# Attention by pairs of heads, its last weight slab moved behind the heads, and the output scaled as it is evicted

### Which function is being tuned?

```python
kv = (h @ kv_w).reshape(bsz, s, 2, ATTN_HEADS, ATTN_HEAD_DIM)      # 16 heads of 64
q  = (h @ q_w).reshape(bsz, s, ATTN_HEADS, ATTN_HEAD_DIM)
# per head of a group: banded scores with a T5 bias
sc = jnp.where(valid, q @ k.T * 64 ** -0.5 + bias, -jnp.inf)
m = max(sc, -1); pr = jnp.exp(sc - m); den = jnp.sum(pr, -1)
o = (pr @ v) / den
lse = mean over the heads of a group of (m + jnp.log(den))
wts = jax.nn.softmax(jnp.stack(lses, -1), -1) * 3                  # three groups: 6, 5 and 5 heads
o = concatenate([outs[g] * wts[..., g]]) @ o_w
h = layer_norm(DN_ALPHA * h + o)
```

### What does the change do?

- Heads are worked in pairs. The four score products of a pair are issued as head a, head b, head a, head b (the two heads lie on rows 0 to 63 and 64 to 127), instead of both products of one head and then of the other.
- The probabilities of each pair have their own home (`pT`), instead of two buffers in turn.
- The slabs of the second K and Q halves come before the second V half, whose second unit (19) is the last entry of the list. The values products of heads 0 to 7 stay in the list; those of 8 to 15 follow it.
- The group weights are computed before unit 19 is evicted. The outputs of heads 8 to 15 are scaled as VectorE evicts them from PSUM; those of 0 to 7 are copied by ScalarE and scaled in place as before.
- The first four transposed tiles of the output stand between the values products of heads 8 to 11 and 12 to 15, the other four between the two token tiles of the first half of the out-projection. Five matmuls that only kept TensorE running (L738) are gone.
- GpSimd's low parts of the last two slabs that it splits stand behind the scaling of the residual, those of the first out-projection slab behind the first scaled output.

```diff
--- before.py
+++ after.py
@@ -215,7 +215,10 @@
         take(KD * S)
         lnst2 = take(64)
         scb = take(2 * 384).rearrange("p (b c) -> p b c", b=2)
-        pT = take(2 * 384).rearrange("p (b c) -> p b c", b=2)
+        pT_at = top[0]
+        take(3 * 768)
+        pT_homes = [pT_at, pT_at + 768] * 3 + [pT_at + 2 * 768, work]
+        pT = [arena[:, at:at + 768].rearrange("p (b c) -> p b c", b=2) for at in pT_homes]
         am = take(12 * 32).rearrange("p (a q h) -> p a q h", a=12, q=2)
         aT_high = split_arena[:, top[0]:top[0] + KD * S].rearrange("p (k s) -> p k s", k=KD)
@@ -321,7 +324,7 @@
         pre += [(J_Z + 2 * i, wide, slab(in_w, 6 + i, KD)) for i in range(4)]
         pre += [(J_OUT + 2 * i, tall, slab(out_w, i, 4)) for i in range(4)]
         mid = [(J_ATT + 2 * i, wide, slab(w, c, KD)) for i, (w, c) in enumerate((
-            (kv_w, 0), (q_w, 0), (kv_w, 2), (kv_w, 3), (kv_w, 1), (q_w, 1)))]
+            (kv_w, 0), (q_w, 0), (kv_w, 2), (kv_w, 1), (q_w, 1), (kv_w, 3)))]
         mid += [(J_ATT + 12 + 2 * i, tall, slab(o_w, i, 4)) for i in (0, 1)]
         def unit_buffer(u):
@@ -505,13 +508,13 @@
             return 5 if L == 0 else 0
-        def token_transposes(pe, src, first_bank, done, halves):
-            for k in range(KD):
+        def token_transposes(pe, src, tiles, done, halves):
+            for k in tiles:
                 if k % 4 == 0:
                     pe.wait_ge(halves, k // 4 + 1)
                 for t in range(TB):
-                    b = bank[first_bank + k // 2]
+                    b = bank[4 + k // 2]
                     c = (k % 2) * S + t * P
                     last = nc.tensor.transpose(b[:, c:c + P], src[:, t, k * P:(k + 1) * P], ident)
                 if k % 2:
@@ -943,14 +946,18 @@
                 pe.wait_ge(att["ev_a"], u // 2 + 1)
                 pe.wait_ge(att["ev_v"], (u + 1) // 2)
-            def scores(n):
-                projected(UNIT_OF_HEADS[n // 2])
-                if n >= 2:
-                    pe.wait_ge(att["prob"], n - 1)
-                b, r, k = bank[4 + n % 2], HD * (n % 2), n // 2
-                mm(b[:, 0:P], qT[r:r + HD, k, 0:P], kT[r:r + HD, k, 0:P], start=True, stop=True)
-                mm(b[:, P:P + S], qT[r:r + HD, k, P:S], kT[r:r + HD, k, :], start=True,
-                   stop=True).then_inc(att["score"], 1)
+            def scores(m):
+                projected(UNIT_OF_HEADS[m])
+                if m:
+                    pe.wait_ge(att["negmax"], 2 * m)
+                for i in range(2):
+                    r = slice(HD * i, HD * i + HD)
+                    mm(bank[4 + i][:, 0:P], qT[r, m, 0:P], kT[r, m, 0:P], start=True, stop=True)
+                for i in range(2):
+                    r = slice(HD * i, HD * i + HD)
+                    mm(bank[4 + i][:, P:P + S], qT[r, m, P:S], kT[r, m, :], start=True,
+                       stop=True).then_inc(att["score"], 1)
             def turn(n):
@@ -967,10 +974,10 @@
                 pe.wait_ge(att["ptc"], n + 1)
                 if n % 4 == 0 and n >= 8:
                     pe.wait_ge(att["oc"], n // 4 - 1)
-                b, c, n2 = bank[2 + n // 4 % 2], (n % 4) * P, n * HD
-                mm(b[:, c:c + HD], pT[:, n % 2, 0:P], v[:, 0, n2:n2 + HD], start=True, stop=True)
-                mm(b[:, c + HD:c + P], pT[:, n % 2, P:2 * P], v[:, 0, n2:n2 + HD], start=True, stop=False)
-                mm(b[:, c + HD:c + P], pT[:, n % 2, 2 * P:3 * P], v[:, 1, n2:n2 + HD], start=False,
+                b, c, n2, p = bank[2 + n // 4 % 2], (n % 4) * P, n * HD, pT[n // 2]
+                mm(b[:, c:c + HD], p[:, n % 2, 0:P], v[:, 0, n2:n2 + HD], start=True, stop=True)
+                mm(b[:, c + HD:c + P], p[:, n % 2, P:2 * P], v[:, 0, n2:n2 + HD], start=True, stop=False)
+                mm(b[:, c + HD:c + P], p[:, n % 2, 2 * P:3 * P], v[:, 1, n2:n2 + HD], start=False,
                    stop=True).then_inc(att["pv"], 1)
             for kind, n in ATT_ORDER:
@@ -979,11 +986,16 @@
                 elif kind == "scores":
                     scores(n)
                 elif kind == "turn":
-                    turn(n)
-                else:
-                    values(n)
-            keep_clock(5, 4)
-            token_transposes(pe, osb, 4, att["oT"], att["o"])
+                    turn(2 * n)
+                    turn(2 * n + 1)
+                elif kind == "values":
+                    values(2 * n)
+                    values(2 * n + 1)
+            for n in range(8, 12):
+                values(n)
+            token_transposes(pe, osb, range(4), att["oT"], att["o"])
+            for n in range(12, AH):
+                values(n)
             def o_block(k, tiles, halves=(0, 1)):
                 if k < 4:
@@ -1001,7 +1013,10 @@
                 return last
             for k in range(4):
-                o_block(k, range(TB))
+                o_block(k, (0,))
+            token_transposes(pe, osb, range(4, KD), att["oT"], att["o"])
+            for k in range(4):
+                o_block(k, (1,))
             pe.drain().then_inc(w_used, 4)
             for t in range(TB):
                 for c in range(2):
@@ -1088,6 +1103,8 @@
                 if n == 2:
                     pool.wait_ge(att["den"], 1)
                     T(am[:, 3, :, 0:3], am[:, 3, :, 0:3], am[:, 9, :, 0:3], ALU.pow).then_inc(att["root"], 1)
+                    pool.wait_ge(att["o"], 1)
+                    low_chunks(range(24, 28))
                 if n == 1:
                     low_chunks(range(3))
                 for t in range(TB):
@@ -1100,9 +1117,10 @@
                     scale_shift(2, 0, 4 * n + 2, 4)
                 if n == 1:
                     pool.wait_ge(xn_ready, TB * n + 2)
-                    low_chunks(range(3, 28))
+                    low_chunks(range(3, 20))
                     for t in range(TB):
                         scale_shift(n, t, 4 * (n + 1), 2 + t)
+                    low_chunks(range(20, 24))
         @block.scalar
         def _(act):
@@ -1363,9 +1381,9 @@
             def pt_copy(n):
                 act.wait_ge(att["pt"], n + 1)
-                if n >= 2:
-                    act.wait_ge(att["pv"], n - 1)
-                A(pT[:, n % 2, :], bank[6 + n % 2][:, 0:384], ACT.Copy).then_inc(att["ptc"], 1)
+                if n in (4, 6, 8, 10):
+                    act.wait_ge(att["pv"], n - 2)
+                A(pT[n // 2][:, n % 2, :], bank[6 + n % 2][:, 0:384], ACT.Copy).then_inc(att["ptc"], 1)
             def o_copy(n):
@@ -1380,15 +1398,16 @@
                         projected(n)
                     high_chunks(CHUNKS_AFTER.get(n, 0))
                 elif kind == "scores":
-                    probabilities(n)
+                    probabilities(2 * n)
+                    probabilities(2 * n + 1)
                 elif kind == "turn":
-                    pt_copy(n)
-                elif kind == "values" and n % 4 == 3:
-                    if n == AH - 1:
-                        act.wait_ge(att["lse"], 1)
-                        A(am[:, 6, :, 0:3], am[:, 6, :, 0:3], ACT.Exp).then_inc(att["wexp"], 1)
-                    o_copy(n)
+                    pt_copy(2 * n)
+                    pt_copy(2 * n + 1)
+                elif kind == "values" and n % 2:
+                    o_copy(2 * n + 1)
+                elif kind == "weights":
+                    act.wait_ge(att["lse"], 1)
+                    A(am[:, 6, :, 0:3], am[:, 6, :, 0:3], ACT.Exp).then_inc(att["wexp"], 1)
             load_ln(2)
             load_ln(3)
             high_chunks(4)
@@ -1859,7 +1878,7 @@
                               ).then_inc(att["ev_v"], 1)
             def logits(n):
-                dve.wait_ge(att["score"], n + 1)
+                dve.wait_ge(att["score"], n - n % 2 + 2)
                 if n >= 2:
                     dve.wait_ge(att["pt"], n - 1)
                 s = scb[:, n % 2, :]
@@ -1875,52 +1894,67 @@
             for i, (a, n) in enumerate(AGROUPS):
                 V.memset(am[:, 9, :, i:i + 1], 1.0 / n)
             fold_bias(1)
+            def product(out, a, b):
+                return V.tensor_tensor(out, a, b, ALU.mult)
+            def group_weights():
...
+                dve.wait_ge(att["oc"], 2)
+                o4 = osb[:, :, 0:512].rearrange("p t (r c) -> p t r c", r=AH // 2)
+                product(o4, o4, am[:, 8, :, 0:8].unsqueeze(3).to_broadcast([P, TB, AH // 2, HD])
+                        ).then_inc(att["o"], 1)
+            def scaled_heads(n):
+                dve.wait_ge(att["pv"], n + 4)
+                return product(osb[:, :, n * HD:(n + 4) * HD].rearrange("p t (j c) -> p j t c", j=4),
+                               bank[2 + n // 4 % 2][:, :].rearrange("p (j t c) -> p j t c", j=4, t=TB),
+                               am[:, 8, :, n:n + 4].rearrange("p t j -> p j t").unsqueeze(3).to_broadcast([P, 4, TB, HD]))
             dve.wait_ge(tb_in, 64)
             for kind, n in ATT_ORDER:
```

(94 more changed lines are left out.)

### What does the profiler show before the change?

How to read it: one execution, slowest core, us unless ns; L and a number is a source line. 1 busy time by engine, 2 the same in 40 slices (tenths; PEclk the granted TensorE clock), 3 DMA queues, 4 the chain that set the end, 5 groups by cost and what they waited for, 6 DMA issues and landing times.

```text
span 1235.2 us, 17589 instructions
## 1 busy us (share of the span) xinstructions
PE 1197.6 (97%) x6520; PEld 706.8 (57%) x6520; DVE 460.2 (37%) x892; ACT 337.0 (27%) x574; POOL 214.0 (17%) x111
## 2 busy tenths in 40 slices
PE   8999999999999999999999899999999999999995
PEld 6997777544544555544444587876444545544442
DVE  3776774632222222223222434556222222222234
ACT  5578962211111111111111444421111111111110
POOL 2366874100000000000000675601000000000000
PEclk9999999999999999999999999999999999999998
DMA  9723447999999999999999543269999999999991
GB/s 371 270 103 137 171 167 308 376 410 428 428 428 429 428 429 427 413 423 431 427 430 426 226 148 126 97 264 394 378 430 427 429 428 429 427 419 426 428 426 70
DMA packets 34534, 427.09 MB, mean 346 GB/s; under 512 B 3664, under 2 KB 5872, under 8 KB 8000
## 3 DMA queue, kind: packets, MB, share of 16 engines
q1 hardware_dynamic: 32064, 416.12, 81.1%
q10 hardware_dynamic: 2240, 9.66, 2.1%
q0 software_dynamic: 192, 0.79, 0.4%
HBM read 424.69 MB, written 1.87 MB: 345 GB/s over the span
## 4 chain that ended last, share of the span: by engine, by line
PE 89%; DVE 7%; ACT 2%; issue 1%; POOL 0%; ACTq 0%; DVEq 0%
PE bank L780 33%; PE bank L842 17%; PE bank L763 9%; PE bank L936 4%; PE bank L688 3%; PE bank L552 3%; PE bank L827 3%; PE bank L828 2%; PE bank L934 2%; PE bank L998 2%; DVE arena L1491 1%; DVE arena L1539 1%; PE bank L669 1%; PE bank L813 1%; PE bank L738 1%
## 5 line engine op out<-in xcount | busy, mean ns | idle before, releaser
L780 PE MATMUL bank<-ring,arena 128*64 128x512 f32 x928 | 410.1, 594 | 0.0
L489 POOL TENSOR_TENSOR split_ring<-ring,split_ring 128x1024 fp32r<-128x1024 f32 x56 | 138.8, 2504 | 501.6 <-ACT split_ring L482 500.5
L842 PE MATMUL bank<-reach_down,arena 128*64 (+1 forms) x464 | 206.0, 595 | 2.1 <-DVE arena L1697 2.1
L842 PE MATMUL bank<-ring,arena 128*64 128x512 f32 x464 | 205.8, 595 | 0.0
L780 PE MATMUL bank<-reach_gate,arena 128*64 (+1 forms) x464 | 205.7, 593 | 0.0
L780 PE MATMUL bank<-reach_up,arena 128*64 (+1 forms) x464 | 205.5, 595 | 0.0
L780 PEld LDWEIGHTS bank<-ring,arena 128*64 128x64 f32 x928 | 123.7, 137 | 136.6 <-issue 126.1
L1713 DVE TENSOR_TENSOR arena<-arena,bank 128x512 f32<-128x512 f32 x116 | 72.3, 682 | 170.5 <-PE bank L828 170.5
L763 PE MATMUL bank<-arena 128*128 128x128 f32 x928 | 115.5, 277 | 0.7 <-DVE arena L1791 0.7
L763 PEld LDWEIGHTS bank<-arena 128*128 128x128 f32 x928 | 108.2, 192 | 2.2 <-issue 2.2
L842 PEld LDWEIGHTS bank<-reach_down,arena 128*64 128x64 f32 x464 | 60.8, 136 | 83.9 <-issue 80.6
(11 more groups left out here) (276 smaller groups left out, 1483.0 us busy)
## 6 DMA issues: line engine op xcount, KB each, us to landing
reach_gate<-in_gate_w SPq DMA_DIRECT2D x29, 2048.0 KB, 17.0
reach_up<-in_up_w SPq DMA_DIRECT2D x29, 2048.0 KB, 21.5
reach_down<-in_down_w SPq DMA_DIRECT2D x29, 2048.0 KB, 20.5
ring<-in_gate_w SPq DMA_DIRECT2D x27, 2048.0 KB, 17.1
ring<-in_up_w SPq DMA_DIRECT2D x27, 2048.0 KB, 17.4
ring<-in_down_w SPq DMA_DIRECT2D x27, 2048.0 KB, 14.4
ring<-in_in_w SPq DMA_DIRECT2D x9, 2048.0 KB, 21.7
ring<-in_out_w SPq DMA_DIRECT2D x4, 2048.0 KB, 8.5
```

The source lines that it names most:

```text
L489: unit.tensor_tensor(split_ring[:, j % RING, here], ring[:, j % RING, here], split_ring[:, (j + 1) % RING, here], ALU.subtract).then_inc(d ...
L780: last = mm(bank[out_bank][64 * e:64 * e + 64, :], exT[:, k, 64 * e:64 * e + 64], w, start=k == 0, stop=k == KD - 1)
L842: last = mm(bank[5 + c][64 * e:64 * e + 64, :], hidT[:, k, 64 * e:64 * e + 64], w, start=k == 0, stop=k == 3)
```

### How fast was the old version?

| | |
|---|---|
| median of 3 runs | 1233.36 us (1231.95 to 1235.09) |
| the profiled execution | 1237.24 us, its span 1235.2 us |
| TensorE busy | 1197.6 us (97%) |
| VectorE, ScalarE, GpSimd busy | 460.2, 337.0, 214.0 us |
| DMA | 427.09 MB, mean 346 GB/s |
| chain that ended last, by engine | PE 89%, DVE 7%, ACT 2%, issue 1% |
| granted TensorE clock, mean | 0.995 of full |

### What did the forecast say?

TensorE was taken to bound the kernel where the change acts. Holes freed 12 us, less waits that leave about 7.5 us, plus 1 us from score products: 8.5 us less, 1225 us, range 1220 to 1231.

### What happened to the run time?

Faster: a run takes 1.2% less time than it did.

| | before | after |
|---|---|---|
| median | 1234.22 us (4 runs, 1231.95 to 1237.19) | 1219.29 us (4 runs, 1216.31 to 1221.27) |
| ratio to before | | 0.9877, 95% interval 0.9854 to 0.9901 |
| span of the profiled execution | 1235.2 us | 1215.8 us |
| start of unit 4 to end of the out-projection | 712.86 to 837.13: 124.27 us | 709.93 to 819.57: 109.64 us |
| from there to the end of the span | 398.1 us | 396.2 us |

The kernel is 14.9 us faster by the medians; 1225 us was forecast, with a range down to 1220. The stretch from unit 4 to the out-projection's end holds all that the change touches in TensorE's order from the first scores on, and it is 14.63 us shorter. The other 4.8 us between the two spans lie ahead of it (2.9 us) and behind it (1.8 us); the medians do not have them.

The account below looks back on a forecast made before the run.

Parts of the forecast that it names:

- the term for the score products: Score products, 0.46 and 0.43 us a head: interleaving two row halves may save 1 to 4 us over sixteen heads, 1 counted.
- The holes: TensorE's waits at unit 13, in the tail and at the heads: filling them could free 12 us, leaving about 7.5 us.
- put back 4.5 us: Waits set against the freed holes: unit 19's eviction about 1 us, gaps some 2.5 us, unit 11's slab a microsecond.
- The tail: Last heads to out-projection: waits for group weights, scaling and ScalarE's splitting lose 6.3 us, to be filled with other work.
- The wait for unit 13's slab: Unit 13 waited for ScalarE and GpSimd to split its slab: 3.1 us of hole counted.
- wait for the slab of unit 11: In the new slab order TensorE may wait a microsecond for unit 11's slab.
- gaps at the heads: Gaps of about 0.25 us at the heads, 2.7 us together, of which some 2.5 us would stay.
- Nothing is given back later: Expert stage: its slabs wait for ring slots freed by the out-projection, so DMA and TensorE both move forward by as much.
- The forecast's way to the other side: GpSimd late with second Q and out-projection slabs, about 10 us of waits: holes only move, 1238 us; chance of slower 0.05.

### Why was the prediction wrong in its size?

**The direction and the stage were right, the size was not.** A gain of 8.5 us was forecast, 14.9 us was measured, and 1219.29 us lies just below the range's end of 1220.

**The step that failed is the term for the score products.** The forecast counted 1 us for interleaving the products of the two row halves, out of "1 to 4 us", and named no row for that size. They gave 6.7 us. One head's two products took 0.84 us before; two heads' four products take 0.85 us after. With both heads' products put on the same 64 rows, in the same order and to the same two banks (a kernel that leaves out the scores of the odd heads), a pair took 1.51 us and the kernel 1225.04 us, 5.8 us more than the changed one. So 5.3 of the 6.7 us, eight times 0.66 us, are the two row halves at work at the same time, and this cause is shown: the two heads' matmuls start 6 to 7 ns apart, and on one row half at least 0.1 us. The other 1.4 us come from putting two heads' products next to each other at all, since even on one row half a pair takes 0.17 us less than two heads took apart. The Trainium skill has the rule, in "TensorEngine Tiling (Array Packing)", section "Key Properties": different tiles can load weights and multiply in parallel, and for 64 rows its table of the theoretical speedup says up to 2 times. The trace agrees, 1.69 to 0.85 us. Interleaving itself was not needed: with head a's two products issued before head b's, the kernel took 1218.76 us and a pair 0.86 us. Neighbourhood is enough.

**The holes were nearly right in sum, by errors that partly cancel.** The forecast freed 12 us of holes and put back 4.5 us, net 7.5 us. The traces have 9.6 us before (5.08 idle, 4.51 in matmuls that compute nothing) and 3.1 us after, net 6.5 us. The tail was right, 6.3 us forecast and 6.4 us found. The wait for unit 13's slab was counted as 3.1 us from the chain of waits and was 1.1 us: a chain that leaves an engine does not say that the engine stood still. On the other side, no wait for the slab of unit 11 came, nor did the forecast 2.5 us of gaps at the heads stay. That two heads at a time leave fewer places where TensorE waits for another engine is a likely reason, which no run takes apart.

**About 1.4 us more were not in the sum.** The largest part seen is the first values product of a head. It mostly took 0.36 us behind scores before; after, with the scores of two heads together and values behind units or other values, it takes 0.17 or 0.22 us.

**Nothing is given back later, as forecast.** The expert stage's weights were asked for at 807.96 instead of 825.64 us, and from the out-projection to the end it takes 396.2 us instead of 398.1.

**The main cause.** In the stage, which is 14.6 us shorter, 5.3 us come from score products of both row halves at once, 6.5 us from fewer holes, and 2.9 us from smaller work: neighbouring score products (1.4 us) and the net of small items above. The new order pays without the row halves: the kernel with all products on one row half is still 9.2 us faster than before. The row halves do not pay without the new order. With the pairs alone in the old order the kernel took 1240.9 us, 4.6 us more than the before beside it: TensorE came to unit 13 earlier, waited there 5.5 us instead of 1.1, waited 2.0 us for the last pair's exponentials, and ran at a granted clock of about 0.56 afterwards. With scaling at eviction and the split out-projection added, it still took 1240.16 us. Only with the second V half behind the heads, the lists of chunks ordered for it and the idle matmuls gone does it take 1219.29 us; in the stage that step is 16.7 us. There unit 13 no longer waits for the second Q slab, which cost 5.4 us, and unit 19 gives TensorE 5.6 us of work under the group weights, where 5.4 us of idle matmuls stood. Most of the remaining 4.9 us is work that no longer runs at the lower clock. No run moves the V half, the chunks and the idle matmuls one at a time, so what each is worth by itself stays open.

**The forecast's way to the other side did come, but in the experiments.** It said that GpSimd would be late with the second Q slab, so that holes only move, and gave 1238 us. In the changed kernel no such wait is left. With the V half early and GpSimd's list as the change has it, the kernel took 1241.88 us and unit 13 waited 10.9 us, 6.48 us of it at a stretch; with GpSimd's list of before it took 1240.16 us and unit 13 waited 5.4 us.

### What carries over to other kernels?

Products over 64 rows are worth issuing next to each other when they lie on different halves of the rows; here they also went to different banks, and one bank for both was not tried. Look at the trace for whether two take the time of one. Do it together with the order of what feeds the engine: a faster bottleneck arrives earlier at the next slab, and if that slab's preparation is no earlier, the gain turns into a wait, and with the wait the clock can fall too (with the pairs alone the stage grew by 5.2 us). When reading a chain of waits, take the size of a hole from the engine's own idle time in the timeline or the waits, not from how long the chain stays away from the engine. And before naming the worth of one step, list all that lies between the two kernels compared.

### What was not expected of the hardware?

- The order of four products within a pair of heads makes no difference: 0.85 us alternating, 0.86 us in turn. In turn, the second head's first matmul starts 13 ns after the first head's and 0.31 us ahead of the first head's 256-column product, which the program issues before it. On one row half the four take 1.51 us, more than half of it in the 256-column ones (0.87 us).
- Holes cost more than their length. With the pairs alone, TensorE was idle 5.5 us between 752 and 762 us, and the granted clock in the 4.9 us behind it was 0.54; before, with 1.1 us idle there, the windows around show 1.00. At the lower of the two levels, 1.2 of 2.4 GHz, a values product's two records take 0.43 us instead of 0.22. The Trainium skill's "TensorE: Matmul & The Clock Gate", section "What's actually happening", has these two levels and idleness as what lowers the clock; the trace agrees.
- The first 92 matmuls of the first units took 11.47 us before and 12.77 us after, where the granted clock was 0.60 and then 0.56 between 696.9 and 701 us. Of the experiments two had the long form (12.78 and 12.80 us) and four the short (11.47 or 11.48 us), with the same instructions ahead, so this 1.3 us is not the change's.
